# Convolution output slots issued between the tiles of the preparation ahead of an RWKV-7 recurrence

## The diff under test

Four things move. The head sums of the keys' squares go from between the convolution slots to between the first eight gate slots, with their square root and reciprocal. The convolution's mean and variance sums go from gate slots 12 and 13 to slots 8 and 10. Each convolution slot goes into the preparation, two to each of tiles 0 to 3, all into `ps2`; their weights are split at half width (512) by ScalarE and VectorE instead of at full width by ScalarE and GpSimd, and VectorE evicts them between its nine operations. The norm's broadcast goes from `ps2` to `ps0`, buffers get other places, three pairs become single (`p_kk`, `p_b2`, `p_rk`), and the tables `lw`, `smask` and `erow` are loaded earlier. The low parts of the convolution's input (`cl`) now lie where the gates' input was, so they are made when the last gate slot is done.

```diff
+        def conv_high(act, m):
+            s = m % 2
+            act.wait_ge(raw_in[s], 16 * (m // 2) + 16)
+            act.wait_ge(S["mm_done"], m + 1)
+            nc.scalar.activation(whi[s][:, 0:CT, :].rearrange("p a b -> p (a b)"), raw[s][:, 0:DC], ACT.Copy).then_inc(S["w_hi"], 1)
+        def conv_low_weight(dve, m):
+            s = m % 2
+            dve.wait_ge(S["w_hi"], m + 1)
+            dve.wait_ge(S["w_lo"], m)
+            nc.vector.tensor_tensor(wlo[s][:, 0:CT, :].rearrange("p a b -> p (a b)"), raw[s][:, 0:DC],
+                                    whi[s][:, 0:CT, :].rearrange("p a b -> p (a b)").bitcast(F32), ALU.subtract).then_inc(S["w_lo"], 1)
...
 # ScalarE, tile j of the preparation, behind the three exponentials
+                if j < 3:
+                    conv_high(act, c0 + 2 * j + 2)
...
                 if j + 1 < DT:
                     low_rank(j + 1)
                     rate_factor(j + 1)
+                if j < 3:
+                    conv_high(act, c0 + 2 * j + 3)
...
 # VectorE: ahead of tile 0, then in tile j
+            dve.wait_ge(psum_free[1], n0 // 2 + 1)
...
+            for j in range(CT):
+                conv_low(j)
+            conv_low_weight(dve, n0 + 1)
+            def gated_conv(c):
+                s = c % 2
+                dve.wait_ge(S["mm_done"], n0 + c + 3)
+                if c >= 2:
+                    dve.wait_ge(m1_out[s], 16 * (c // 2))
+                nc.vector.scalar_tensor_tensor(out=pr[s][:, 0:NT], in0=ar[:, c, 0, :], scalar=1.0, in1=span(ps[2]),
+                                               op0=ALU.add, op1=ALU.mult).then_inc(psum_free[s], 1)
...
+                if 1 <= j <= 4:                      # behind p_kk
+                    gated_conv(2 * j - 1)
+                    if j < 4:
+                        conv_low_weight(dve, n0 + 2 * j + 1)
...
+                if j < 4:                            # behind bt
+                    gated_conv(2 * j)
...
+                if j < 3:                            # at the tile's end
+                    conv_low_weight(dve, n0 + 2 * j + 2)
...
 # TensorE
-            dense(pe, "gate", xnh, xnl, part=(0, 8))
-            dense(pe, "gate", xnh, xnl, part=(8, 4))
+            for i in range(4):
+                dense(pe, "gate", xnh, xnl, part=(2 * i, 2))
+                for j in (2 * i, 2 * i + 1):
+                    pe.wait_ge(S["square_ready"], j + 1)
+                    head_sum(j, tmp[j % 2], S["square_summed"] if j < DT - 1 else S["var_ready"])
...
-            for i in range(4):
-                dense(pe, "conv", ch, cl, k_tiles=CT, part=(2 * i, 2), split=("cl_ready", 0) if i == 0 else None)
-                for j in (2 * i, 2 * i + 1):
-                    pe.wait_ge(S["square_ready"], j + 5)
-                    head_sum(j, tmp[j % 2], S["square_summed"] if j < DT - 1 else S["var_ready"])
+            dense(pe, "gate", xnh, xnl, part=(8, 2), inside=lambda s, k: conv_mean() if (s, k) == (0, 1) else None)
+            dense(pe, "gate", xnh, xnl, part=(10, 2), inside=lambda s, k: conv_variance() if (s, k) == (0, 4) else None)
+            dense(pe, "gate", xnh, xnl, part=(12, 4))
+            def conv_slot(c):
+                s, m = c % 2, n0 + c
+                pe.wait_ge(S["w_lo"], m + 1)
+                if c:
+                    pe.wait_ge(psum_free[1 - s], (m - 1) // 2 + 2)
...
+                for k in range(CT):
...
+                    for q, (a, b) in enumerate(((whi[s], cl), (whi[s], ch), (wlo[s], ch))):
+                        for h in range(2):
+                            last = nc.tensor.matmul(cut(ps[2], h), a[:, k, :], b[:, k, h * HALF:(h + 1) * HALF],
+                                                    start=(k == 0 and q == 0), stop=(k == CT - 1 and q == 2))
+                last.then_inc(S["mm_done"], 1)
...
+            low_rank(0)
             for j in range(DT):
...
                 last.then_inc(S["rnb_ready"], 1)     # broadcast of the inverse norm, now into ps0
                 if j:
                     pe.wait_ge(S["prep_dve"], 9 * (j - 1) + 5)
-                    head_sum(j - 1, p_rk[(j - 1) % 2], S["bonus_used"])
+                    head_sum(j - 1, p_rk, S["bonus_used"])
+                if j < 4:
+                    conv_slot(2 * j)
+                if j + 1 < DT:
+                    low_rank(j + 1)
+                if j < 4:
+                    conv_slot(2 * j + 1)
```

More of the change, by code:

```diff
@@ L130, in program, with slots_at @@
         xnf = [at(f"xnf{s}", V_O + 10240 + s * 2560, [P, NT]) for s in range(2)]
[L131 to L144, removed]
+        ch = at("ch", W_O + T20, [P, CT, NT], F32R)
+        cl = at("cl", B_O + T20 // 2, [P, CT, NT], F32R)
+        erow = at("erow", W_O + T20 + 4 * CT * NT, [16, D])
+        acc_o = W_O + T20 + 4 * CT * UW
+        tmp_o = acc_o + 4 * CT * NT + 2 * 2624
+        def slots_at(offset, *names):
+            return [at(n, offset + q * 2560, [P, NT]) for q, n in enumerate(names)]
+        p_kf, p_m = slots_at(W_O, "p_kf0", "p_kf1"), slots_at(W_O + 5120, "p_m0", "p_m1")
+        p_l, p_ta = slots_at(W_O + 10240, "p_l0", "p_l1"), slots_at(W_O + 15360, "p_ta0", "p_ta1")
+        p_L = slots_at(acc_o, "p_L0", "p_L1")
+        p_kk, p_b2 = slots_at(acc_o + 5120, "p_kk", "p_b2")
+        p_e1 = slots_at(tmp_o, "p_e0", "p_e1")
+        p_rk = at("p_rk", tmp_o + 5248, [P, NT])
+        lw = at("lw", tmp_o + 7808, [P, D])
+        smask = at("smask", W_O + 64000, [P, NT])
+        rn = at("rn", W_O + 64000 + 2560, [16, NT])
+        assert tmp_o + 7808 + 4096 <= W_O + 63232
         o = W_O
@@ L1096, in _ @@
                 sp.dma_start(io["conv_s"][:, j, :, :], streams(up[:, j, :], BUF + SEQ, BUF + TS, TS, BUF)).then_inc(S["stored"], 16)
+            sp.dma_start(lw[:], io["lw"]).then_inc(S["lw_in"], 16)
+            sp.dma_start(smask[:], io["smask"]).then_inc(S["lw_in"], 16)
             load_slots(sp, SLOTS["gate"][0], SLOTS["conv"][0])
@@ L1101, in _ @@
             sp.dma_start(io["shift_out"], shout[:]).then_inc(S["stored"], 16)
+            sp.wait_ge(S["cs_ready"], CT)
+            sp.dma_start(erow[:], io["erow"]).then_inc(S["lw_in"], 16)
             load_slots(sp, SLOTS["conv"][0], SLOTS["orwkv"][0] + 2)
[L1104 to L1108, removed]
             for h, half in enumerate((EVEN, ODD)):
@@ L1219, in _, with rwkv_gate, gate_high @@
             n0 = SLOTS["gate"][0]
[L1220 to L1237, removed]
+            for j in range(DT):
+                hi_part(act, 0, n0 + j + 1)
+                if j >= 2:
+                    act.wait_ge(S["square_summed"], j - 1)
+                nc.scalar.activation(tmp[j % 2][:, 0:NT], kt[:, j, :], ACT.Square, scale=v1("k_k", j)).then_inc(S["square_ready"], 1)
+                act.wait_ge(S["mm_done"], n0 + j + 3)
+                nc.scalar.activation(ar[:, j, 0, :], span(ps[j % 2]), ACT.Tanh, scale=0.5).then_inc(psum_free[j % 2], 1)
+            def rwkv_gate(j):
+                s = j % 2
+                act.wait_ge(S["mm_done"], n0 + 8 + j + 3)
+                if j >= 2:
+                    act.wait_ge(g2_out[s], 16 * (j // 2))
+                nc.scalar.activation(tmp[s][:, 0:NT], span(ps[s]), ACT.Tanh, scale=0.5).then_inc(psum_free[s], 1)
+            def gate_high(j):
+                hi_part(act, 0, n0 + 8 + j)
+            gate_high(1)
+            act.wait_ge(S["var_ready"], 1)
+            nc.scalar.activation(rn[:], span(ps[3])[0:16, :], ACT.Sqrt).then_inc(S["dev_ready"], 1)
             act.wait_ge(S["stored"], 16 * 2 * CT)
@@ L1241, in _ @@
                 nc.scalar.activation(up[:, j, 0:NT], acc[:, j, :], ACT.Square).then_inc(S["square_ready"], 1)
-            rwkv_gate(2, False)
-            act.wait_ge(S["var_ready"], 1)
+            rwkv_gate(0)
+            gate_high(2)
+            rwkv_gate(1)
+            gate_high(3)
+            act.wait_ge(S["var_ready"], 2)
             nc.scalar.activation(pr[0][:, 0:NT], span(ps[2]), ACT.Sqrt, bias=eps(1)).then_inc(S["dev_ready"], 1)
-            rwkv_gate(3, False)
+            rwkv_gate(2)
+            gate_high(4)
+            rwkv_gate(3)
+            gate_high(5)
             for j in range(CT):
@@ L1248, in _ @@
                 nc.scalar.activation(up[:, j, 0:NT], acc[:, j, :], ACT.Tanh).then_inc(S["ct_ready"], 1)
+            rwkv_gate(4)
+            gate_high(6)
             for j in range(CT):
@@ L1251, in _ @@
                 nc.scalar.activation(ch[:, j, :], acc[:, j, :], ACT.Copy).then_inc(S["ch_ready"], 1)
[L1253 to L1267, removed]
+            rwkv_gate(5)
+            gate_high(7)
+            rwkv_gate(6)
+            conv_high(act, SLOTS["conv"][0])
+            rwkv_gate(7)
+            conv_high(act, SLOTS["conv"][0] + 1)
             def low_rank(j):
                 s = j % 2
-                act.wait_ge(S["z_ready"], j + 1)
+                act.wait_ge(S["z_ready"], 2 * j + 1)
                 if j >= 2:
@@ L1275, in low_rank @@
```

(124 more changed lines are left out.)

## What the kernel has to compute

```python
proj = xn @ p["w_in"]
conv_in, pr, gates = ...                                     # GLU columns, RWKV columns, sigmoid of the merge gates
c = causal_depthwise_conv(u) + p["b_dw"]                     # 512 channels, 31 taps
c = _layernorm(c, p["ln_conv_g"], p["ln_conv_b"])
conv_out = jax.nn.silu(c) @ p["w_o_conv"]                    # 512 -> 1024
kk = kf * p["k_k"]
kk = kk / jnp.maximum(jnp.sqrt(jnp.sum(kk * kk, -1, keepdims=True)), 1e-12)   # per head of 64
decay, a = low_rank(wd), low_rank(ad)                        # 64 -> 1024 each
kf = kf * (1.0 + (a - 1.0) * p["k_a"])
y, new_wkv = _wkv7(r, decay, kf, v, kk, a, wkv_state)        # the recurrence
bonus = jnp.sum(r * kf * p["r_k"], -1, keepdims=True) * v
merged = gates[..., :D_MODEL] * conv_out + gates[..., D_MODEL:] * rwkv_out
```

## The kernel as it stood

| | before |
|---|---|
| median of 3 runs | 1666.16 us (1660.83 to 1666.47) |
| span of the profiled execution | 1662.5 us |
| PE busy | 1525.1 us (92%) |
| DVE busy | 847.7 us (51%) |
| ACT busy | 477.1 us (29%) |
| POOL busy | 507.0 us (30%) |

### Its profile

How to read it: one execution, slowest core, us unless ns; L and a number is a source line. 1 busy time by engine, 2 the same in 40 slices (tenths; PEclk the granted TensorE clock), 3 DMA queues, 4 the chain that set the end, 5 groups by cost and what they waited for, 6 DMA issues and landing times.

```text
span 1662.5 us, 34638 instructions
## 1 busy us (share of the span) xinstructions
PE 1525.1 (92%) x14022; PEld 1419.8 (85%) x14022; DVE 847.7 (51%) x1201; ACT 477.1 (29%) x728; POOL 507.0 (30%) x312
## 2 busy tenths in 40 slices
PE   5999999998865899988999999769999999999995
PEld 5999999998524899964899999439999999999995
DVE  5499999705596766347447630327422112211247
ACT  4222222224561223412122432322333122212221
POOL 3455542034300000001454012006444334433441
PEclk9999999999866999987799999989999999999997
DMA  4212235233301110223132442362122212222222
GB/s 154 72 67 76 76 83 82 76 106 111 115 0 14 16 15 15 61 85 124 64 127 95 147 151 106 136 245 73 66 76 73 78 64 75 76 76 76 76 84 81
DMA packets 75850, 141.05 MB, mean 85 GB/s; under 512 B 43328, under 2 KB 46016, under 8 KB 73712
## 3 DMA queue, kind: packets, MB, share of 16 engines
q1 hardware_dynamic: 71760, 134.30, 25.3%
q0 software_dynamic: 1280, 5.24, 0.8%
q10 hardware_dynamic: 2720, 0.20, 0.1%
HBM read 124.76 MB, written 12.99 MB: 83 GB/s over the span
## 4 chain that ended last, share of the span: by engine, by line
PE 53%; issue 21%; DVE 11%; POOL 9%; ACT 2%; DMA 1%; POOLq 0%; SPq 0%; DVEq 0%; ACTq 0%; PEldq 0%
PE ps L395 37%; PE ps L500 11%; POOL wlo L373 7%; POOL hdl L1918 2%; PE ps L1979 1%; PE ps L2102 1%; DMA kc<-in_kc 1%; DVE ar L1675 1%; DVE wlo L343 1%; DVE acc L1514 1%; PE ps L2025 1%; DVE p_L L1620 1%; PE ps L2111 1%; ACT whi L337 0%; ACT pex L1385 0%
## 5 line engine op out<-in xcount | busy, mean ns | idle before, releaser
L373 POOL TENSOR_TENSOR wlo<-raw,whi 128x1024 fp32r<-128x1024 f32 x149 | 378.4, 2539 | 552.5 <-ACT whi L362 552.1
L362 ACT ACTIVATE whi<-raw 128x1024 fp32r<-128x1024 f32 x158 | 166.8, 1055 | 280.3 <-PE ps L395 272.7
L395 PE MATMUL ps<-fnl,whi 128*128 128x320 f32 x704 | 160.7, 309 | 0.0
L395 PE MATMUL ps<-fnh,wlo 128*128 128x320 f32 x704 | 160.4, 309 | 0.0
L395 PE MATMUL ps<-fnh,whi 128*128 128x320 f32 x704 | 160.4, 309 | 0.0
L395 PE MATMUL ps<-xnl,whi 128*128 128x320 f32 x672 | 153.7, 310 | 1.3 <-DVE wlo L373 1.3
L395 PE MATMUL ps<-xnh,wlo 128*128 128x320 f32 x672 | 153.2, 309 | 0.0
L395 PE MATMUL ps<-xnh,whi 128*128 128x320 f32 x672 | 153.1, 309 | 0.0
L395 PEld LDWEIGHTS ps<-fnl,whi 128*128 128x128 f32 x704 | 117.7, 188 | 0.3
L395 PEld LDWEIGHTS ps<-fnh,wlo 128*128 128x128 f32 x704 | 117.7, 188 | 0.0
L395 PEld LDWEIGHTS ps<-fnh,whi 128*128 128x128 f32 x704 | 117.6, 188 | 0.0
(11 more groups left out here) (337 smaller groups left out, 3258.8 us busy)
## 6 DMA issues: line engine op xcount, KB each, us to landing
raw<-in_slots SPq DMA_DIRECT2D x174, 512.0 KB, 3.3
kc<-in_kc SPq DMA_DIRECT2D x4, 2048.0 KB, 8.9
vc<-in_vc SPq DMA_DIRECT2D x8, 1024.0 KB, 8.6
xin<-in_x SPq DMA_DIRECT2D x4, 640.0 KB, 7.7
tmp_g<-tmp POOLq DMA_DIRECT2D x8, 320.0 KB, 2.5
tmp_m<-pr POOLq DMA_DIRECT2D x8, 320.0 KB, 3.4
m1t<-tmp_m SPq DMA_DIRECT2D x1, 2560.0 KB, 12.9
t2t<-tmp_g SPq DMA_DIRECT2D x1, 2560.0 KB, 18.8
```

Of the source, the lines that this page charges most:

```text
L362: nc.scalar.activation(whi[s][:].rearrange("p a b -> p (a b)"), raw[s][:], ACT.Copy).then_inc(S["w_hi"], 1)
L373: on.tensor_tensor(wlo[s][:].rearrange("p a b -> p (a b)"), raw[s][:], whi[s][:].rearrange("p a b -> p (a b)").bitcast(F32), ALU.subtract) ...
L395: last = nc.tensor.matmul(cut(ps[s], h, n), a[:, k, :], b[:, k, h * w:(h + 1) * w], start=(k == 0 and q == 0), stop=(k == k_tiles - 1 and ...
```

## Expected

Between gates and recurrence, TensorE was taken to bound tiles 0 to 3 and VectorE the later tiles. Gates 9 us later plus 82 us behind them make 91 against 112, 21 us less: 1645 us, range 1637 to 1654.

## On the chip

Run time went down by 0.95%.

| | before | after |
|---|---|---|
| median | 1665.58 us (4 runs) | 1648.31 us (4 runs, 1647.7 to 1649.05) |
| ratio | 1 | 0.9905, 95% interval 0.9891 to 0.9919 |
| span of the profiled execution | 1662.5 us | 1646.0 us |

The kernel is 17.3 us faster, inside the range, by less than the 21 us of the sum. The recurrence begins at 487.38 instead of 502.08, 14.7 us earlier; the other 1.8 us of the span's 16.5 come behind it. Over the traces of all five kernels shown here that last stretch took 1158.1 to 1160.4 us (1160.4 before, 1158.6 after), and why it differs stays open.

A forecast was written before the change was run, and what follows sets the result against it.

The forecast's parts named there:

- the 21 us of the sum: Last gate matmul to recurrence: 9 us of later gates plus 82 us behind them, 91 against 112, 21 us less.
- The stretch behind the gates: Gates' end to recurrence: 112.0 us before; 6 + 9.6 + 3 x 12.2 = 52, then 6.9 and three tiles of 7.57, 82 us.
- a tile with two slots: Tiles 0 to 3 of the preparation: TensorE-bound, 11.7 us of work, about 12.2 with the PSUM hand-over (9.6 the first).
- The three tiles behind tile 4: Last three tiles of the preparation: 7.57 us each from scan to scan, the VectorE-bound time of before.
- The gates: Gate slots: end 9.1 us later, as the keys' head sums (4 x 2.27 us) move into slots TensorE already fills.
- Tile 4: Preparation, behind the tiles with slots: the tile's remainder with one more eviction takes 6.9 us.
- The strongest way to the other side: Tiles 0 to 3: at TensorE clock 0.65 a tile takes 18 us, 25 more in all; 1670 us; slower 0.05.

## Afterwards

### Why the prediction was right

The main cause of the 17.3 us (1665.58 to 1648.31) is that the convolution's eight output slots now run on TensorE while VectorE works on the preparation's tiles, where before the two stages followed each other and each left one of the two engines partly idle (in the preparation before, TensorE was busy for 46 of 61 us, at a granted clock of 0.65). With the slots put in front of the preparation again, and all the rest of the change kept, the kernel took 0.9976 of the time before instead of 0.9905, and the recurrence began at 499.5 us instead of 487.4. So about 12 us are the interleaving's, and about 4 us come from the rest of the change together. These are most likely the reciprocal and the norm chain that left the path, less what the change adds to the gates; they were not run one by one.

Point by point, the account from the end of the gates before (390.1 us) to the recurrence:

- The stretch behind the gates was forecast to fall from 112.0 to 82 us. It fell to 82.9 (404.5 to 487.4). Inside it a tile with two slots was forecast to be bound by TensorE and to take 12.2 us, 11.7 of work and 0.5 of hand-over; it took 11.82, 11.2 of work and 0.6 of waiting for VectorE's eviction. The three tiles behind tile 4, the fifth, keep VectorE's 7.57 us, as forecast.
- The gates were forecast to end 9.1 us later, for the head sums put among them. They ended 14.4 us later (404.5). This is the term of the sum that was mis-sized, by 5.3 us, and it makes most of the 6.2 us by which the recurrence's start came short of the forecast (14.7 us earlier instead of 20.9). The change also loads two tables, 832 KB, ahead of the first gate slot's weights on the same queue, and the prediction has no term for this. These weights were issued 2.7 us later and put to use 4.6 us later (at 266.6 instead of 262.0). TensorE stood idle for 3.67 us and then ran at 1.2 instead of 2.4 GHz until about 275.5 (granted clock 0.50), about 2.5 us more; a wait of 1.35 us ahead of the second gate slot, which the kernel before had, fell away. Together that is about 4.8 of the 5.3 us, and the remaining half microsecond stays unexplained. With the two tables loaded later the wait and the slow clock were gone and the work behind the gates began 4.1 us earlier; the 1.35 us were back, and the gates there began 0.6 us later. In two other kernels with the tables loaded early the idle time was 2.53 and 1.80 us, so the 3.67 us are the largest of three.
- Tile 4, the first behind those with two slots, was forecast at 6.9 us from the broadcast norm's use to the next scan and took 9.0. One VectorE product of two inputs there took 2.98 instead of 0.88 us beside a GpSimd subtraction (the low part of later weights) that began 0.08 us ahead of it. With that subtraction held back until the preparation's end the product took 0.88 us. The prediction has no term for this either. The tiles ahead of it were 1.0 us shorter than forecast, which hid about half of it in the sum: luck.
- The strongest way to the other side, a mean clock of 0.65 in the tiles with slots and a time of 1670 us, did not come: the granted clock was 1.00 from 420 to 450 us, and fell to 0.58 in the last tiles, which VectorE bounds.

The Trainium skill, page "SBUF — State Buffer", section "Who interferes with whom", says that a VectorE instruction with two SBUF inputs contends with a GpSimd instruction that reads SBUF, and that the later one blocks until the first is done. The trace agrees: the product ended at 461.66 us, 0.68 us behind the subtraction's end at 460.98, which leaves the product most of its own 0.88 us to do.

The Trainium skill, page "DMA: Bandwidth & Descriptors", section "Two DMAs through the same engine are not ordered", says that descriptors of one queue on one DMA engine start in order. The runs are in keeping with it, though they show landings and not starts: `lw`, 512 KB behind small stores that took 10.2 us to land, took 13.5 us, and 4.6 us where it was loaded later, away from them.

What stays open: 1.8 us of the span's gain lie behind the recurrence's start, where the prediction forecast nothing; that they bring the measured time nearer to the forecast is luck. Loading the tables later and holding the subtraction back gave 0.9891 and 0.9889 of the time before, against 0.9905 with the change as it is; the intervals overlap, so the size of either in time is not shown.

### What to carry to other kernels

When one stage is bound by TensorE and the next by VectorE, laying them over each other saves at most what the less busy engine's work would take by itself; work out the joint tile by summing both engines' operations in the order of their hand-overs, and take the larger (here TensorE's 11.2 us, and 0.6 of hand-over on top). Then look at the small things that the rearrangement brings along: a table loaded earlier stands ahead of someone else's weights in the queue, and a GpSimd operation that was harmless may fall beside a VectorE operation on the path. A wait can cost TensorE twice, once idle and once at the lower clock: here the wait of 3.67 us did, and one of 1.35 us, at a granted clock of 1.00, did not.

### What was not expected of the hardware

A load of 512 KB that lands in 4.6 us elsewhere in the kernel took 13.5 us behind four stores of 120 KB in pieces of 120 bytes, which took 10.2 us each to land; that it is these stores that held it was not tried apart. An idle time of 3.67 us on TensorE cost about 2.5 us more in clock: ten pairs of matmuls took 5.4 us instead of 2.9. A VectorE product of two SBUF inputs took 2.98 us instead of 0.88 beside a GpSimd subtraction that had begun 0.08 us earlier.
